# Moving the modulation weight blocks of a two-layer hybrid backbone, and loading x ahead of the first of them

## The chip, the cores and the metric

The kernel runs on all 8 cores of one Trainium2 chip, each core on its own share of the sequences, with no exchange between cores. The metric is the device time in microseconds (us) of the slowest core. Engines are TensorE (PE; its weight loads are PEld), VectorE (DVE), ScalarE (ACT), GpSimd (POOL) and SyncE (SP). POOL and SP issue the DMAs: POOL's carry the weight blocks and cast them from 32 bit to bf16 on the way, SP's carry everything else.

## The reference, cut to what matters

Two trunk layers. In each, a modulation vector of 6 x 1024 values per token class is a product of `silu(c)` with a 1024 x 6144 matrix. Its six parts shift, scale and gate the mixer and the MLP:

```
mod = silu(c) @ w_ada[l] + b_ada[l]
sh1, sc1, g1, sh2, sc2, g2 = split(mod, 6)
h = rmsnorm(x, norm1_g) * (1 + sc1) + sh1
x = x + g1 * mixer(h)        # retention, SSD (Mamba-2), RG-LRU side by side, then w_out
h = rmsnorm(x, norm2_g) * (1 + sc2) + sh2
x = x + g2 * conv_ffn(h)
```

Only `sh1` and `sc1` are needed before the mixer. `g1` is first needed where the output projection is added to x, `sh2`, `sc2` after that, `g2` at the end of the MLP.

## The kernel before, in words

Each core holds six segments of 256 tokens, in two groups: group 0 has four segments (1024 tokens), group 1 two. The program runs layer 0 group 0, layer 0 group 1, layer 1 group 0, layer 1 group 1. A group's stages are: retention (`pe_ret`: q, k, v and g projections, chunk states, then a loop of 12 windows `w` with scores and outputs, called the attention loop below), the middle (`pe_mid`: lru projection, z projection, lru gates, then 14 steps `x` of the xbc projection with a convolution on DVE), the SSD scan (`pe_ssdscan`: a state pass over 8 chunks, then one turn per chunk `c`), the output projection, and the MLP.

The modulation matrix is loaded in 12 blocks per layer, `("ada", 0)` to `("ada", 11)`, each 128 x 4096 values. `pe_ada` multiplies one of them with `scT` (32 small matmuls, L946). Blocks 0 to 3 make `sh1` and `sc1`, 4 and 5 `g1`, 6 to 9 `sh2` and `sc2`, 10 and 11 `g2`. The modulation is worked out in group 0's stages and serves both groups. `dve_mod` reads a range of blocks out of PSUM.

All weights pass through slots `wbuf`. The list `order` says in which order they are loaded, `used` in which order PE is done with them. A small planner gives each piece the slot that comes free first; in the mixer stages of group 0 there are three slots (0 to 2). `load_free(upto)` on POOL issues every next piece whose slot was last used by a piece of rank up to `upto`, and waits on POOL for PE to be done with that piece. So a piece in the list has to be used before the piece three places further on can be loaded, and a late piece holds up POOL.

Before the change, blocks 4 to 11 stand in group 0's retention: 4 after q, 5 after k, 6 and 7 after the chunk states, 8 to 11 at every third window of the attention loop. `dve_mod(l, 4, 12)` reads them at its end. Layer 1's blocks 0 to 3 stand in layer 0's scan at `c` = 1 to 4.

At the start of the program SP issues `cT`, `pk`, the first half of x (8 DMAs), the table `ctab`, the second half of x (8), then `flags`, `s0lru`, `pkf`, `cmat`, `rope` (cosines and sines, in rows of 256 B), the retention state, and the third part of x. POOL waits only for `pk`, and issues blocks 0 to 3 at once:

```
            q.wait_ge(*at("ld_pk", 1))
            load_next(q, e, 4)
            q.wait_ge(*at("ld_x01", 7))
            load_free(q, e, -1)
```

The first normalisation (`act_first`, `dve_norm`) needs both halves of x, and the scaling that writes `hT` (L1100) needs blocks 0 to 3. After it DVE waits for `cmat` (`dve_halo`) and for `rope` before it rotates the first q chunk (L1468).

Of the kernel before, what the change touches and what calls it, by code (L numbers as in the profile page):

```python
# [13 lines left out]
L = 2  # L14
# [121 lines left out]
def emit(known):  # L136
# [7 lines left out]
    s0ssd_d = din("s0_ssd", [L, 2, 128, 384])  # L144
# [14 lines left out]
    with ExitStack() as st:  # L159
# [47 lines left out]
        def layout0():  # L207
# [228 lines left out]
        ADA = dict(q=(4,), k=(5,), v=(6, 7), s=(8, 9, 10, 11))  # L436
# [6 lines left out]
        for l in range(L):  # L443
            ret0 = [p for n in ("q", "k", "v", "g") for p in mine(l, 0, (n,)) + ada(l, ADA.get(n, ()))] + ada(l, ADA["s"])
            rest = mine(l, 0, ("xbc", 0), ("xbc", 1)) + (ada(1, range(4)) if l == 0 else []) + mine(l, 0, *outs, *ups, ("dn", 0), ("dn", 1))
            order += ret0 + mine(l, 0, ("lru",), ("z",)) + rest
            used += ret0 + mine(l, 0, ("z",), ("lru",)) + rest
# [98 lines left out]
        def sp_program(e):  # L546
# [16 lines left out]
            for l, g, seg0, nseg in both:  # L563
# [13 lines left out]
                if g == 0:
                    q.wait_ge(*at("dve_ylru", l, g))
                for d in range(2 if g == 0 else 0):
                    e.dma_start(out=B.ssd.S0[:, d, :], in_=s0ssd_d[l, d]).then_inc(*tick("ld_s0", l, g, "ssd", d, by=16))  # L580
# [53 lines left out]
        def pe_ret(q, e, l, g, R, hT, nseg):  # L634
# [17 lines left out]
            for pi, nm in enumerate(("q", "k", "v")):  # L652
# [18 lines left out]
                if (l, g, nm) == (0, 0, "q"):  # L671
                    q.wait_ge(*at("dve_ada", 0, 0))
                for piece in ADA[nm] if g == 0 and nm != "v" else ():
                    pe_ada(q, e, l, piece, 7)
# [16 lines left out]
            for piece in ADA["v"] if g == 0 else ():  # L691
                pe_ada(q, e, l, piece, 7)
# [34 lines left out]
            for w in range(6 * ntb):  # L727
# [5 lines left out]
                if g == 0 and w % 3 == 2:  # L733
                    pe_ada(q, e, l, ADA["s"][w // 3], 7)
# [20 lines left out]
        def pe_mid(q, e, l, g, U, Z, hT, nseg):  # L755
# [17 lines left out]
            q.wait_ge(*(at("dve_ada", l, 4) if g == 0 else at("dve_ryt", *K, 3 * ntb - 1)))  # L773
# [49 lines left out]
            for x in range(7 * ntb):  # L823
# [44 lines left out]
        def pe_ssdscan(q, e, l, g, Z, nch):  # L868
# [3 lines left out]
            if g == 1:  # L872
# [36 lines left out]
            for c in range(nch):  # L909
# [5 lines left out]
                elif g == 1:  # L915
# [1224 lines left out]
```

## Time and profile before

| what | us |
|---|---|
| median of 3 runs (lowest, highest) | 1870.16 (1860.85, 1994.94) |
| the profiled execution, its own time | 1861.87 |
| its span, core 1, the slowest | 1860.3 |
| spans of the eight cores | 1835.8 to 1860.3 |
| busy PE, DVE, ACT, POOL in that span | 1431.0, 1237.7, 904.4, 377.6 |

The rows below are of core 1. In a row of the timeline, the first number is the start in us from the span's start, the second the duration, then engine, line of the kernel, operation, what it writes and reads, the number of instructions, and in brackets how long the engine sat idle before it and what ended that. No engine is busy all the time; what counts is which wait ends last in a stage.

### The profile page before, as it was taken

What the parts mean: (1) busy time and instruction counts of PE and PEld (TensorE: products, weight loads), DVE (VectorE), ACT (ScalarE), POOL (GpSimd) and SP (SyncE); (2) the same over time, 40 slices, a digit from 0 to 9 for tenths busy, and PEclk for the clock granted to TensorE, in tenths of its full rate; (3) what the DMA queues carried; (4) which work ended last, traced back from release to release, by engine and by line L of the source; (5) the groups of instructions that cost most, each with busy time, mean ns of one, the idle gap of its engine ahead of it and who ended that gap; (6) DMA issues with size and microseconds to landing.
All of it is one profiled execution on the core that took longest, in us unless ns stands there. A gap on an engine that the chain in (4) does not pass through costs nothing.

```text
span 1860.3 us, 29933 instructions; the slowest of 8 cores (1835.8 to 1860.3 us)
## 1 busy us (share of the span) xinstructions
PE 1431.0 (77%) x10338; PEld 945.2 (51%) x10338; DVE 1237.7 (67%) x1902; ACT 904.4 (49%) x1518; POOL 377.6 (20%) x410
## 2 busy tenths in 40 slices
PE   0666844776998988689895784467699898867987
PEld 0334532435886544348653453243588754533863
DVE  1676477837998346749865747874799934674874
ACT  1533663436555446345643367433655554633562
POOL 1442005710000200510034200571000020061000
PEclk9978976988999989799997897688899999978999
DMA  9967311363423331289736630105442334127965
GB/s 184 171 105 125 70 23 43 58 101 70 92 55 68 64 69 20 50 138 175 126 68 102 122 72 7 43 1 90 81 92 36 61 71 75 34 50 112 163 116 164
DMA packets 49956, 156.52 MB, mean 84 GB/s; under 512 B 13840, under 2 KB 21904, under 8 KB 40592
## 3 DMA queue, kind: packets, MB, share of 16 engines
q0 software_dynamic: 27072, 130.65, 41.0%
q1 hardware_dynamic: 22736, 23.96, 4.1%
q8 instruction: 86, 1.41, 0.3%
q14 instruction: 62, 0.51, 0.1%
HBM read 271.83 MB, written 13.39 MB: 153 GB/s over the span
## 4 chain that ended last, share of the span: by engine, by line
PE 35%; DVE 25%; issue 17%; DMA 8%; ACT 7%; POOL 5%; SPq 1%; DVEq 1%; POOLq 0%; ACTq 0%
PE psd L629 10%; DVE uacc L1835 10%; DMA wbuf<-wpk 6%; DVE actT L1825 5%; PE psd L998 4%; PE psd L893 4%; PE psd L666 2%; PE psd L833 2%; POOL X L1897 2%; PE psd L702 2%; PE psd L1023 2%; PE psd L769 2%; DMA xT<-xT 2%; DVE cacc L1587 2%; PE psd L778 1%
## 5 line engine op out<-in xcount | busy, mean ns | idle before, releaser
L1023 PE MATMUL psd<-h2T,wbuf 128*128 128x258 bf16 x4224 | 480.2, 275 | 33.6 <-DVE h2T L1556 28.9
L1023 PEld LDWEIGHTS psd<-h2T,wbuf 128*128 128x128 bf16 x4224 | 409.4, 98 | 105.0 <-issue 43.3
L504 POOL DMA_DIRECT2D wbuf<-wpk x168 | 90.0, 538 | 1156.7 <-PE psd L1023 495.5
L629 PE MATMUL psd<-actT,wbuf 128*128 128x512 bf16 x1056 | 243.1, 389 | 24.0 <-DVE uacc L1837 20.7
L1396 ACT ACTIVATE uacc<-psd,pk 128x512 f32<-128x512 f32 x264 | 195.8, 770 | 45.3 <-PE psd L1023 44.5
L1837 DVE SCALAR_TENSOR_TENSOR uacc<-psd,pk,uacc 128x512 f32<-128x512 f32 x264 | 198.2, 751 | 28.5 <-DVE uacc L1835 1.4
L1835 DVE SCALAR_TENSOR_TENSOR uacc<-psd,pk,uacc 128x512 f32<-128x512 f32 x264 | 196.6, 745 | 26.4 <-ACT uacc L1396 26.4
L1778 DVE SCALAR_TENSOR_TENSOR xT<-psd,modT,xT 128x512 f32<-128x512 f32 x96 | 71.8, 748 | 198.5 <-PE psd L629 115.4
L629 PEld LDWEIGHTS psd<-actT,wbuf 128*128 128x128 bf16 x1056 | 105.1, 100 | 152.8 <-issue 38.5
L1384 ACT ACTIVATE uacc<-uacc 128x512 f32<-128x512 f32 x132 | 83.4, 632 | 191.7 <-DVE uacc L1837 191.6
L893 PE MATMUL psd<-X,cmat 128*128 128x384 f32 x192 | 95.2, 656 | 39.9 <-POOL X L1897 39.9
L666 PE MATMUL psd<-wbuf,hT 128*128 128x384 bf16 x576 | 106.8, 336 | 18.2 <-ACT hT L1100 10.7
L1587 DVE SCALAR_TENSOR_TENSOR cacc<-psd,pk,cacc 128x512 f32<-128x512 f32 x126 | 92.7, 748 | 15.6 <-ACT cacc L1222 6.5
L998 PE MATMUL psd<-ycT,wbuf 128*128 128x512 bf16 x384 | 97.9, 408 | 5.7 <-ACT ycT L1332 5.7
L833 PE MATMUL psd<-hT,wbuf 128*128 128x259 bf16 x672 | 96.3, 307 | 2.8 <-ACT gi L1211 2.7
L1825 DVE TENSOR_TENSOR actT<-uacc,uacc 128x512 bf16<-128x512 f32 x132 | 90.1, 683 | 1.2 <-ACT uacc L1384 1.2
L893 PEld LDWEIGHTS psd<-X,cmat 128*128 128x128 f32 x192 | 47.2, 258 | 74.8 <-issue 65.5
L1897 POOL TENSOR_TENSOR X<-cmat,laT 128x768 f32<-128x768 f32 x48 | 77.2, 1627 | 37.7 <-PE psd L893 37.6
L666 PEld LDWEIGHTS psd<-wbuf,hT 128*128 128x128 bf16 x576 | 55.5, 101 | 52.7 <-issue 23.6
L833 PEld LDWEIGHTS psd<-hT,wbuf 128*128 128x128 bf16 x672 | 71.5, 109 | 19.6 <-issue 3.4
L1887 POOL TENSOR_TENSOR Vss<-XStok,dte 128x384 bf16<-128x384 bf16 x48 | 43.1, 922 | 134.4 <-DVE dte L1641 127.3
L998 PEld LDWEIGHTS psd<-ycT,wbuf 128*128 128x128 bf16 x384 | 39.5, 104 | 57.9 <-issue 18.7
(218 smaller groups left out, 2111.4 us busy)
## 6 DMA issues: line engine op xcount, KB each, us to landing
wbuf<-wpk POOLq DMA_DIRECT2D x72, 1024.0 KB, 14.7
wbuf<-wpk POOLq DMA_DIRECT2D x32, 704.0 KB, 8.0
wbuf<-wpk POOLq DMA_DIRECT2D x24, 768.0 KB, 8.2
wbuf<-wpk POOLq DMA_DIRECT2D x32, 256.0 KB, 6.1
xT<-xT SPq DMA_DIRECT2D x24, 256.0 KB, 22.2
yT<-yo SPq DMA_DIRECT2D x24, 256.0 KB, 2.1
o_ssd<-Sst SPq DMA_DIRECT2D x24, 192.0 KB, 2.0
wbuf<-wpk POOLq DMA_DIRECT2D x8, 512.0 KB, 7.7
```

Of the source, the lines that this page charges most:

```text
L629: ins = e.matmul(out=ps[bank][:, :], lhsT=wv[:, kc, :], rhs=bufs[g].actT[:, kc, tb * 512:(tb + 1) * 512], start=(kc == 0), stop=(kc == 21))
L666: ins = e.matmul(out=ps[i % 5][:, 0:384], lhsT=chunk(hT, kc, c), rhs=wv[:, kc, :], start=(kc == 0), stop=(kc == 7))
L833: ins = e.matmul(out=pair(pd[x % 3])[:, s2, 0:259], lhsT=wv[:, kc, (fc % 4) * 128:(fc % 4 + 1) * 128], rhs=hT[:, kc, 2 * p + s2, 0:259], s ...
L893: ins = e.matmul(out=ps[2 * own + half][:, 0:384], lhsT=STRICT[d], rhs=Z.X[:, d, 3 * half:3 * half + 3, :].rearrange("p a b -> p (a b)"), ...
L998: ins = e.matmul(out=ps[1 + i % 5][:, :], lhsT=wv[:, kc, :], rhs=B.ycT[:, kc, tb * 512:(tb + 1) * 512], start=(kc == 0), stop=(kc == 7))
L1023: ins = e.matmul(out=pair(pd[u % 4])[:, s2, 0:258], lhsT=wv[:, kc, j * 128:(j + 1) * 128], rhs=B.h2T[:, kc, 2 * p + s2, :], start=(kc == 0 ...
L1396: e.activation(out=ua[:], in_=pair(pd[u % 4])[:, :, 1:257], func=AF.Identity, scale=pk[:, l, wc:wc + 1], bias=pk[:, l, wb:wb + 1]).then_in ...
L1587: ins = e.scalar_tensor_tensor(out=ca[:], in0=x3[:, :, tap:tap + 256], scalar=pk[:, l, wc + tap:wc + tap + 1], in1=ca[:], op0=ALU.mult, op ...
L1825: e.tensor_tensor(out=B.actT[:, i // ntb, (i % ntb) * 512:(i % ntb + 1) * 512].rearrange("p (a b) -> p a b", a=2), in0=B.uacc[(2 * i + 1) ...
L1835: e.scalar_tensor_tensor(out=ua[:], in0=u3[:, :, 0:256], scalar=pk[:, l, wc:wc + 1], in1=ua[:], op0=ALU.mult, op1=ALU.add).then_inc(*tick( ...
L1837: e.scalar_tensor_tensor(out=ua[:], in0=u3[:, :, 2:258], scalar=pk[:, l, wc + 2:wc + 3], in1=ua[:], op0=ALU.mult, op1=ALU.add).then_inc(*t ...
L1897: ins = e.tensor_tensor(out=Z.X[:, d, :, :], in0=bc(TRI[d].unsqueeze(1), [128, 6, 128]), in1=bc(Z.la[:, d, c, :].unsqueeze(2), [128, 6, 12 ...
```

## The change

1. Blocks 4 to 11 leave group 0's retention. Blocks 4, 5, 6 go into the middle at steps x = 7, 10, 12 (`ADA_MID`), block 7 to the head of the scan, blocks 8 to 11 into the scan at c = 0 to 3, and layer 1's blocks 0 to 3 in layer 0's scan to c = 4 to 7 (`ADA_SCAN`). The lists `order` and `used` follow. `dve_mod(l, 4, 12)` becomes `dve_mod(l, 4, 8)` after the scan's state pass and `dve_mod(l, 8, 12)` after the scan. PE waits for the one at c = 0 and for the other before the output projection.
2. At the start POOL waits for `ctab` and issues block 0 alone, waits for the second half of x and issues blocks 1 to 3, waits for block 0 to land, and goes on with q and k.
3. The scan's carried-in state `S0s` gets a place of its own, and SP loads it once the lru gates are done, ahead of the wait for `dve_lst`.

```
-        ADA = dict(q=(4,), k=(5,), v=(6, 7), s=(8, 9, 10, 11))
+        ADA_MID = {7: 4, 10: 5, 12: 6}
+        ADA_SCAN = {l: ([(l, p) for p in range(8, 12)] + ([(1, p) for p in range(4)] if l == 0 else [])) for l in range(L)}
...
-            ret0 = [p for n in ("q", "k", "v", "g") for p in mine(l, 0, (n,)) + ada(l, ADA.get(n, ()))] + ada(l, ADA["s"])
-            rest = mine(l, 0, ("xbc", 0), ("xbc", 1)) + (ada(1, range(4)) if l == 0 else []) + mine(l, 0, *outs, *ups, ("dn", 0), ("dn", 1))
-            order += ret0 + mine(l, 0, ("lru",), ("z",)) + rest
+            ret0 = mine(l, 0, ("q",), ("k",), ("v",), ("g",))
+            rest = ada(l, range(7, 12)) + (ada(1, range(4)) if l == 0 else []) + mine(l, 0, *outs, *ups, ("dn", 0), ("dn", 1))
+            order += ret0 + mine(l, 0, ("lru",), ("z",), ("xbc", 0), ("xbc", 1)) + ada(l, range(4, 7)) + rest
...
+                if g == 0 and x in ADA_MID:
+                    q.wait_ge(*at("act_sm", *K))
+                    pe_ada(q, e, l, ADA_MID[x], 6)
...
-            q.wait_ge(*at("ld_pk", 1))
-            load_next(q, e, 4)
+            q.wait_ge(*at("ld_tab", 0))
+            load_next(q, e, 1)
             q.wait_ge(*at("ld_x01", 7))
+            load_next(q, e, 3)
+            q.wait_ge(*at("w3", 0))
             load_free(q, e, -1)
...
-                load_free(q, e, rank[l, g, ("xbc", 0)])
+                load_free(q, e, rank[(l, 0, ("ada", 7)) if g == 0 else (l, 1, ("xbc", 0))])
...
-                if K == (0, 0) and 3 <= c < 6:
-                    load_free(q, e, rank[1, 0, ("ada", c - 3)])
+                if g == 0 and 2 <= c < len(ADA_SCAN[l]) + 1:
+                    al, piece = ADA_SCAN[l][c - 2]
+                    load_free(q, e, rank[al, 0, ("ada", piece)])
```

What POOL issues from the start of layer 0's retention to its attention loop, before. A row of 128x4096 from `wpk` is a modulation block or lru or xbc 0, one of 128x3072 is q, k, v, g, z or xbc 1.

```order
L504 DMA wbuf_27_69<-wpk 128x3072
L504 DMA wbuf_28_70<-wpk 128x4096
L504 DMA wbuf_26_68<-wpk 128x3072
L1911 DMA lruw_54<-lruw 128x128 x16
L1914 DMA wdt_67<-wpk 128x48 x2
L1942 MEMSET Sbf_94 128x3072
L1852 MEMSET Vp_85 128x6144
L504 DMA wbuf_27_69<-wpk 128x4096
L504 DMA wbuf_28_70<-wpk 128x3072
L504 DMA wbuf_26_68<-wpk 128x4096
L504 DMA wbuf_27_69<-wpk 128x4096
L1861 TENSOR_TENSOR Vs_86<-Vtok_82,rend_59 128x384 x16
```

And the same stretch now:

```order
L507 DMA wbuf_27_69<-wpk 128x3072
L507 DMA wbuf_28_70<-wpk 128x3072
L507 DMA wbuf_26_68<-wpk 128x3072
L1917 DMA lruw_54<-lruw 128x128 x16
L1920 DMA wdt_67<-wpk 128x48 x2
L1950 MEMSET Sbf_94 128x3072
L1857 MEMSET Vp_85 128x6144
L507 DMA wbuf_27_69<-wpk 128x3072
L507 DMA wbuf_28_70<-wpk 128x4096
L1866 TENSOR_TENSOR Vs_86<-Vtok_82,rend_59 128x384 x16
```

Before, the rows are q, block 4, k, then block 5, v, block 6, block 7. Now they are q, k, v, then g and lru: four modulation blocks are gone from between the projections, and lru, which stood behind block 11, stands behind g.

PE from the chunk states (L689, now L688) into the attention loop, before:

```order
L689 MATMUL psd<-Vs_86,Ktok_84 128x256 x24
L946 MATMUL psd<-scT_50,wbuf_26_68 128x2 x32
L946 MATMUL psd<-scT_50,wbuf_27_69 128x2 x32
L702 MATMUL psd<-hT_77,wbuf_28_70 128x512 x48
L717 MATMUL psd<-QT_87,KTp_88 128x256 x8
L745 MATMUL psd<-Am_65_107,Vp_85 128x256 x4
```

Now:

```order
L688 MATMUL psd<-Vs_86,Ktok_84 128x256 x24
L699 MATMUL psd<-hT_77,wbuf_27_69 128x512 x48
L714 MATMUL psd<-QT_87,KTp_88 128x256 x8
L740 MATMUL psd<-Am_65_107,Vp_85 128x256 x4
```

Blocks 6 and 7 (`scT`) no longer stand between the states and the g projection. In the middle of the same group PE now has, around the steps x = 10 and 11 (L831 is the xbc projection, L818 the turning of an earlier step, L949 a modulation block):

```order
L818 MATMUL psd<-identb_48,BCT_142 128x128 x4
L949 MATMUL psd<-scT_50,wbuf_27_69 128x2 x32
L831 MATMUL psd<-hT_77,wbuf_26_68 128x259 x16
L818 MATMUL psd<-identb_48,BCT_142 128x128 x4
L831 MATMUL psd<-hT_77,wbuf_26_68 128x259 x16
```

Block 5 stands between the turning that follows step 10 and the projection of step 11, where before the two followed each other.

## Rows read from the trace of the kernel before

**Rows 1.** Spans and granted clock by core.
```profile
core 0: 1839.7 us, clock 0.897
core 1: 1860.3 us, clock 0.887
```

**Rows 2.** The start: timeline of POOL, ACT and DVE.
```profile
10.42 2.11 POOL L504 DMA_DIRECT2D wbuf<-wpk  x4 [2.44 <-DMA pk<-pk]
...
50.88 4.27 ACT L1093 ACTIVATE sq<-xT 128x512 bf16<-128x512 f32 x8 [19.52 <-DMA xT<-xT]
...
64.09 11.44 ACT L1100 ACTIVATE hT<-tmpx,modT,A 128x512 bf16<-128x512 f32 x16 [1.76 <-DVE A L1430]
...
75.94 0.56 DVE L1468 TENSOR_TENSOR rt<-psd,rope 128x384 f32<-128x384 f32 x1
```

**Rows 3.** DMA queues in 12-14, 26-30, 50-52 and 56-66 us, in this order.
```profile
q1 hardware_dynamic: 373, 0.68, 100.4%
...
q0 software_dynamic: 71, 0.57, 83.9%
q1 hardware_dynamic: 71, 0.20, 17.4%
...
q1 hardware_dynamic: 1677, 0.52, 113.9%
...
q0 software_dynamic: 214, 1.42, 92.0%
```

**Rows 4.** Layer 0 group 0, timeline of PE, its waits for weights.
```profile
103.15 1.46 PE L666 MATMUL psd<-wbuf,hT 128*128 128x384 bf16 x8 [2.23 <-DMA wbuf<-wpk]
...
133.18 13.50 PE L702 MATMUL psd<-hT,wbuf 128*128 128x512 bf16 x48 [4.45 <-DMA wbuf<-wpk]
...
177.17 0.99 PE L946 MATMUL psd<-scT,wbuf 128*128 128x2 bf16 x32 [2.42 <-DMA wbuf<-wpk]
...
184.70 10.03 PE L769 MATMUL psd<-hT,wbuf 128*128 128x259 bf16 x64 [3.71 <-DMA wbuf<-wpk]
```

**Rows 5.** Layer 1 group 0, timeline of PE, its waits for weights.
```profile
989.98 2.72 PE L666 MATMUL psd<-wbuf,hT 128*128 128x384 bf16 x8 [4.35 <-DMA wbuf<-wpk]
...
1023.72 11.99 PE L702 MATMUL psd<-hT,wbuf 128*128 128x512 bf16 x48 [5.11 <-DMA wbuf<-wpk]
...
1073.69 9.29 PE L769 MATMUL psd<-hT,wbuf 128*128 128x259 bf16 x64 [3.54 <-DMA wbuf<-wpk]
```

**Rows 6.** Layer 0 group 0, timeline of DVE.
```profile
105.30 0.56 DVE L1484 TENSOR_REDUCE vm<-psd 128x6 f32<-128x384 f32 x1 [2.42 <-ACT Vtok L1154]
...
144.92 0.56 DVE L1520 TENSOR_TENSOR KVs<-KVs,Sin 128x384 f32<-128x384 f32 x1
148.22 2.36 DVE L1537 TENSOR_TENSOR Am<-psd,rmask 128x1024 bf16<-128x1024 f32 x2 [2.75 <-PE psd L717]
```

**Rows 7.** Layer 1 group 0, timeline of DVE.
```profile
993.39 0.56 DVE L1484 TENSOR_REDUCE vm<-psd 128x6 f32<-128x384 f32 x1 [7.97 <-ACT Vtok L1154]
...
1037.25 2.36 DVE L1537 TENSOR_TENSOR Am<-psd,rmask 128x1024 bf16<-128x1024 f32 x2 [1.54 <-PE psd L717]
```

**Rows 8.** Chain that ended last, then busy time by stretch (PE, PEld, DVE, ACT, POOL, clock, DMA).
```profile
167.27 17.19 DMA wbuf<-wpk
...
175.00:184.70 9.70, 2.88 (x39) 1.73 (x40) 2.40 (x5) 1.92 (x3) 0.53 (x1) 0.50 1.00 146
```

**Rows 9.** Middle and scan of layer 0 group 0: DVE twice, then PE.
```profile
281.63 2.46 DVE L1587 SCALAR_TENSOR_TENSOR cacc<-psd,pk,cacc 128x512 f32<-128x512 f32 x3 [0.77 <-ACT cacc L1222]
...
295.51 0.95 DVE L1681 TENSOR_TENSOR Sst<-S0s,flags 128x768 f32<-128x768 f32 x1
...
337.25 4.43 PE L893 MATMUL psd<-X,cmat 128*128 128x384 f32 x8 [1.39 <-POOL X L1897]
```

**Rows 10.** DMA issues in 262-264 and 339-341 us: KB each, median us to landing.
```profile
wbuf<-wpk POOLq DMA_DIRECT2D x1, 1024.0 KB, 7.6
...
wbuf<-wpk POOLq DMA_DIRECT2D x2, 1024.0 KB, 12.3
```

More of the change, by code:

```diff
@@ L285, in layout0 @@
             Z.X = AR.alloc("X", [128, 2, 6, 128], F32)
+            assert AR.top <= ga
+            AR.release(yc + 3 * ntok * 2)
             Z.S0 = AR.alloc("S0s", [128, 2, 384], F32)
-            assert AR.top <= ga
+            assert AR.top <= yc + 6 * ntok * 2
             AR.release(first)
@@ L443, in emit @@
         for l in range(L):
-            ret0 = [p for n in ("q", "k", "v", "g") for p in mine(l, 0, (n,)) + ada(l, ADA.get(n, ()))] + ada(l, ADA["s"])
-            rest = mine(l, 0, ("xbc", 0), ("xbc", 1)) + (ada(1, range(4)) if l == 0 else []) + mine(l, 0, *outs, *ups, ("dn", 0), ("dn", 1))
-            order += ret0 + mine(l, 0, ("lru",), ("z",)) + rest
-            used += ret0 + mine(l, 0, ("z",), ("lru",)) + rest
+            ret0 = mine(l, 0, ("q",), ("k",), ("v",), ("g",))
+            rest = ada(l, range(7, 12)) + (ada(1, range(4)) if l == 0 else []) + mine(l, 0, *outs, *ups, ("dn", 0), ("dn", 1))
+            order += ret0 + mine(l, 0, ("lru",), ("z",), ("xbc", 0), ("xbc", 1)) + ada(l, range(4, 7)) + rest
+            used += ret0 + mine(l, 0, ("z",), ("lru",), ("xbc", 0)) + ada(l, range(4, 7)) + mine(l, 0, ("xbc", 1)) + rest
             dn = lambda k: [(l, 0, ("dn", k))]
@@ L574, in sp_program @@
                 sp_ret(q, e, l, g, B.ret, seg0, nseg)
+                if g == 0:
+                    q.wait_ge(*at("pe_gate", l, g, 15))
+                for d in range(2 if g == 0 else 0):
+                    e.dma_start(out=B.ssd.S0[:, d, :], in_=s0ssd_d[l, d]).then_inc(*tick("ld_s0", l, g, "ssd", d, by=16))
                 q.wait_ge(*at("dve_lst", l, g))
                 e.dma_start(out=olru_d[l, :, seg0:seg0 + nseg, :], in_=B.lru.lst[:]).then_inc(*tick("out_lru", l, g, by=16))
[L577 to L580, printed above, removed]
                 for n in range(1, nch, 2):
@@ L670, in pe_ret @@
                 M.note("pe_rp", "piece", wi)
[L671 to L674, printed above, removed]
             if g == 1:
@@ L690, in pe_ret @@
                 ins.then_inc(*tick("pe_rkv", *K, n))
-            for piece in ADA["v"] if g == 0 else ():
-                pe_ada(q, e, l, piece, 7)
             if g == 1:
@@ L732, in pe_ret @@
                     scores(w + 1)
-                if g == 0 and w % 3 == 2:
-                    pe_ada(q, e, l, ADA["s"][w // 3], 7)
                 if g == 1 and w == 2:
@@ L772, in pe_mid @@
             q.wait_ge(*at("act_rln", *K, 3 * ntb - 1))
-            q.wait_ge(*(at("dve_ada", l, 4) if g == 0 else at("dve_ryt", *K, 3 * ntb - 1)))
+            if K == (0, 0):
+                q.wait_ge(*at("dve_ada", 0, 0))
+            elif g == 1:
+                q.wait_ge(*at("dve_ryt", *K, 3 * ntb - 1))
             for c in range(nch):
@@ L871, in pe_ssdscan @@
             own, kvp, cb, so = scan_banks(g)
-            if g == 1:
+            if g == 0:
+                pe_ada(q, e, l, 7, 6)
+            else:
                 q.wait_ge(*at("dve_res2", l, 0, 10))
@@ L914, in pe_ssdscan @@
                     q.wait_ge(*at("dve_st", *K, c - 1, 0))
-                elif g == 1:
-                    q.wait_ge(*at("dve_res2", l, 0, 11))
+                else:
+                    q.wait_ge(*(at("dve_ada", l, 4) if g == 0 else at("dve_res2", l, 0, 11)))
                 for d in range(2):
@@ L935, in pe_ssdscan @@
                     turn(c - 1)
-                if K == (0, 0) and 1 <= c < 5:
-                    pe_ada(q, e, 1, c - 1, 1)
+                if g == 0 and c < len(ADA_SCAN[l]):
+                    pe_ada(q, e, *ADA_SCAN[l][c], 1)
             turn(nch - 1)
@@ L1542, in dve_ret @@
             normed(3 * ntb - 1)
-            if g == 0:
-                dve_mod(q, e, l, 4, 12, 7)
         def dve_edges(q, e, hT, nseg):
@@ L1712, in attend @@
                 ins.then_inc(*tick("dve_As", *K, c))
+            if g == 0:
+                dve_mod(q, e, l, 4, 8, 6)
             attend(0)
@@ L1811, in dve_program @@
                     dve_mod(q, e, 1, 0, 4, 1)
+                if g == 0:
+                    dve_mod(q, e, l, 8, 12, 1)
                 for i in range(8 * ntb):
```

4 lines of the change are left out of this document (2 added, 2 removed).

## The prediction

> **What bounds the kernel now.** I read the spans of the cores first: the odd cores are the late ones, core 1 the latest, core 0 next to it 20.6 us shorter at nearly the same clock [rows 1]. So the end is set by something that the two do not share equally. The timeline of TensorE (PE) shows it: in group 0's retention the idle times ended by a landing of `wbuf` stand between the projections, once on core 1 for nearly every weight piece [rows 4, 5]. The chain of waits agrees: it runs for 17.19 us through one weight transfer into the lru projection, and in the last 9.7 us of that the DMA engines are busy all the time while PE works 2.88 us, at half clock [rows 8]. Elsewhere the end is not set by weights: in the middle PE and VectorE (DVE) alternate, in the scan PE waits for POOL's `X` [rows 9], and at the start everything waits for x [rows 2]. DVE's rows tell how much of PE's waiting can be got back, since DVE is the next one late [rows 6, 7]. Taken by stage, the bound is DMA in retention of group 0, PE with DVE behind it in the middle, POOL and PE in the scan.
>
> The sum is made against the profiled execution, 1861.87 us, of which the span is 1860.3. The median of the runs shown is 8.3 above it and their lowest 1.0 below, so the profiled one lies near the low end of the runs.
>
> **Part 1, retention of layer 0.** Four blocks of 1 MB no longer stand between the projections. The v projection waited 2.23 us for its weights, and DVE, which drives this stretch with its rotations and has its own idle of 2.42 us there, waits for v's result [rows 4, 6]. Without the wait DVE's chain is 2.4 us earlier; the PE time of blocks 4 and 5 (0.99 us by the row of block 11) was beside DVE's work and gives nothing. The g projection waited 4.45 us and had blocks 6 and 7 ahead of it, so its start could come 4.45 + 2 x 0.9 = 6.3 us earlier, from 133.2 to about 124 when v's 2.4 is counted; it takes 13.50 us and would be done at 138 [rows 4]. But the attention loop needs DVE's state chain, whose last operation ends at 144.92 + 0.56 = 145.5 us [rows 6], and that moves by 2.4 only, to 143.1. The first product of scores then starts on DVE at 143.1 and not at 148.22: 5.1 us gained, and DVE is what is late next. In the loop block 11 with its wait took 2.42 + 0.99 = 3.4 us, the lru projection waited 3.71, and of the 2.8 us of blocks 8 to 10 I count 1, as PE has other gaps there (bounds 0 and 2.8). 5.1 + 3.4 + 3.7 + 1 = **13.1 us**.
>
> **Retention of layer 1.** v waited 4.35 us, and DVE stood idle for 7.97 [rows 5, 7]. Behind the wait v's first eight matmuls took 2.72 us where layer 0's took 1.46 [rows 4, 5]; I expect the chunk at the faster pace once PE doesn't stop ahead of it, and add 1.5, so DVE's chain gains 9.5. DVE's last state operation ended at 1037.25 - 1.54 = 1035.7 [rows 7]; it would end at 1026.2, so the loop starts 11.0 us earlier. g's wait of 5.11 goes into that. The loop gains 3.4 + 1 as before and lru's wait of 3.54 [rows 5]: 11.0 + 4.4 + 3.5 = **18.8 us** .
>
> **Clock.** The 9.7 us up to lru have a granted clock of 0.50 in layer 0, the lower of its two levels, 1.2 GHz [rows 8]; lru's 64 matmuls then take 10.03 and 9.29 us in the two layers [rows 4, 5]; the g projection's 48 matmuls of 512 columns took 13.50 and 11.99. By columns, 64 x 259 against 48 x 512, at g's faster pace lru would take 11.99 x 16.6 / 24.6 = 8.1 us. So up to 1.9 and 1.2 us can come back with the wait. Against it, PE now reaches the loop with 5 to 6 us of waiting for DVE, where it had g's wait before, and may fall to the half clock there, at up to 3 us per layer. I take 0, and keep +3 and -6 for the range.
>
> **The middle.** Blocks 4, 5, 6 are 32 small matmuls each, 0.99 us [rows 4]. Block 5 comes right ahead of step 11's projection, and there DVE's convolution had 0.77 us of idle on the step's first product [rows 9], so nothing hides it: 0.9 us per layer, -1.8 in all. Blocks 4 and 6 stand where DVE is behind PE, block 7 where PE waits for the scan's first `Vss`; 0 for each. POOL's queue is the risk. Behind PE's use of block 5, at 279 us, POOL issues block 7's load, and it waits there for PE to be done with block 7 before it makes `Vss`, at 290.8 until now. A lone block of 1 MB lands in 7.6 us [rows 10], at 287: hidden by 2 to 3 us. If it lands in 15, `Vss` is 5 us late, per layer.
>
> **The scan.** Eight blocks in layer 0, four in layer 1, 0.94 to 0.99 us each. PE waits for POOL's `X` in each turn, 1.39 us in a turn that held a block already [rows 9], so block and wait share one gap: 0. Each block is issued about one turn and a half, 15 to 16 us, ahead of its use, against 7.6 us alone and 12.3 for two in a row [rows 10]. The `dve_mod` ahead of the first turn is 0.3 us; the ones ahead of the output projection are 1 to 2 us while PE waits for the last turn's `syc` of ScalarE anyway: 0.
>
> **The carried-in state.** DVE's operation that reads `S0s` has no wait for a DMA before it [rows 9]; an earlier load gives 0.
>
> **Part 2, the start.** Before, ScalarE squared the second half of x from 50.88 us after a wait of 19.52 for it, started `hT`'s scaling at 64.09, and DVE its first rotation at 75.94 [rows 2]. Four blocks were issued at 10.42, ahead of that half. While only SP's queue moves, 0.68 MB go in 2 us [rows 3], 0.34 MB per us: x's first MB is in by about 16 us, `ctab` by 19. Now block 0 is issued there, its first packets come some 3 us later, and where both queues have work each gets as many packets as the other (71 and 71) [rows 3]. The last part of x therefore shares its time with block 0's 7.3 us, and x is whole at about 31 us (bounds 25 and 32) against 50.9. Blocks 1 to 3 are issued at that point. From about 34 us they move at the weights' own pace, 1.42 MB in 10 us [rows 3]: 3 x 1.05 / 0.142 = 22 us, so block 3 is in at 56 (50 to 58). The sum of blocks 0 to 3 is what `hT` then waits for, +2.5 for the modulation's readout: 58.5 against 64.1, 5.6 us gained and not 20. That is the trade of this part: x comes 20 us earlier, block 3 no earlier than its bytes allow.
>
> What is late next is the tail of SP's queue. `cmat` and `rope` are 1152 and 2048 rows of 256 to 512 B behind x. Alone they go at 1677 packets in 2 us, beside weights they share turn by turn [rows 3], at 71 in 4 us, or 18 per us. In the 3 us between x and blocks 1 to 3 most of them pass; what is left over moves at 18 per us, and a remainder of 700 takes 39 us, to 70 or 75, where the first rotation stood at 75.94 [rows 2]. I take 5 us of the 5.6 and keep -1 to +9 for the range.
>
> The Trainium skill, "DMA: Bandwidth & Descriptors", section "Queues, rings and completion order", says that an engine goes round between the queues that have work and drains a whole packet, of some 9 to 17 descriptors, from one before it turns to the next. The trace shows the turns, with 71 packets of one queue against 71 of the other [rows 3], though not small rows taken by the dozen. By the page's figure the small rows would come about ten times sooner than I assume, and the start would give its full 5.6 us or more, a total of 1828; the first rival below holds that case.
>
> **Sum.** 5 + 13.1 + 18.8 - 1.8 = 35.1 us, 1861.9 - 35.1 = 1826.8. The runs shown reach from 1.0 under the profiled execution to far above it; I add 2 for a median of the new kernel and forecast **1829**. Against the median of 1870.16 that is 2.2%, and about 2% is what a measurement of this kernel can tell from no change: the bar stands at 1832.8, 4 us above the forecast.
>
> **The rivals.**
> - *The start gives more, and the clock comes back.* SP's small rows pass in the gap ahead of blocks 1 to 3 at the 840 per us that they make alone [rows 3], those blocks come at 50 and not 56, and lru runs at the pace of g: 4 to 6 us for the one, up to 3 for the other, and the idle PE of the loop costs nothing: 1812 to 1822. For it: idle PE ahead of lru is what its half clock follows. Against: the equal turns of the queues. 0.15.
> - *The tail of SP's queue or a cold PE eats a good part.* `rope` lands at 75 or later, so the start gives -1 to 0, and the loop starts at half clock in both layers, 6 us: 35.1 - 5 - 6 = 24, 1838 with the 2 of the median; up to 10 more if the even cores, which stand 20.6 us lower [rows 1] and so have less waiting to lose, pay for the same things and come out latest: 1838 to 1848. 0.20.
> - *The middle holds POOL.* Block 7 lands in 15 us and not 7.6, `Vss` is 5 us late in both layers, and part of the stall that retention lost comes back: 1835 to 1848. For it: POOL waits for a load that it has itself just issued. Against: nothing else is in the queue then. 0.09.
> - *The scan runs at the pace of its loads, and the kernel is slower.* Each turn needs a block issued 15 to 16 us before. Cover ends when a block takes longer than that; the price is then the difference, in each of twelve turns. From 35.1 / 12 = 2.9 us over, a landing of about 19 us, all of the gain is gone; at 22 us it is 12 x 6 = 72 more than forecast, 1901, and at 23 it is 1913. Two in a row land in 12.3, and a third kind of traffic, the states that SP writes and reads, would have to add half as much again. 0.04.
> - *The forecast's own terms,* between their bounds, 1820 to 1838: 0.52.
>
> **How the numbers follow.** The likeliest case gives 1829. The range leaves out the lowest tip of the first rival and all of the last, and holds the second and third whole: **1813 to 1848**. Faster by over 2% means under 1832.8: the first rival and three quarters of the forecast's own, 0.15 + 0.38 = 0.53. Slower by over 2%, 0.04 at most; within 2% the rest, 0.43.
>
> **What the changed kernel's profile would show.** At the start: squares of x's second half near 31 us, `hT` near 58 with a wait for block 3, the first rotation at 70 to 72; if that wait is ended by `rope`, the tail was starved. In retention: no wait for `wbuf` ahead of v, g and lru in group 0 of either layer, DVE's idle ahead of v gone, and the first scores on DVE right behind the last state operation. Around step 11: DVE's idle grown from 0.77 to about 1.7. Ahead of the scan: `Vss` as far behind the xbc steps as before; if POOL's wait on block 7 stands there, the third rival is it. In the scan: turns of the same length, PE's waits ended by `X` and not by `wbuf`. The prediction is wrong if blocks 8 to 11 wait in the scan, if the even cores, which had little to gain, end up the latest above 1840, or if the g projection runs past DVE's state chain.

## The result and the profile after

The changed kernel takes 1840.4 us, the median of 4 runs (1838.41 to 1841.11). Against the kernel before on the same chip it is 0.9864 of its time, with a 95% interval of 0.982 to 0.9908. The ratios leave out executions slowed by a lower clock on one die, as the one of 1994.94 behind the median of 1870.16 was, so they are closer to 1 than a ratio of the medians shown. The profiled execution went from 1861.87 to 1838.41 us, 23.5 less, where the prediction's sum had 35.1. On two more chips the ratio was 0.9895 (0.9871 to 0.9919) and 0.9894 (0.9872 to 0.9915). So the change gains about 1.1 to 1.4%. The forecast was 1829; 1840.4 lies in the range given, 1813 to 1848, but the forecast cut of 41 us from the median shown, 2.2%, was too large.

The spans of the cores, to be set beside [rows 1], say where to look first:

```profile
core 0: 1834.0 us, clock 0.890
core 1: 1832.2 us, clock 0.881
core 2: 1834.8 us, clock 0.895
core 3: 1825.3 us, clock 0.889
core 4: 1834.5 us, clock 0.892
core 5: 1828.8 us, clock 0.883
core 6: 1836.9 us, clock 0.886
core 7: 1828.5 us, clock 0.889
```

Core 1, the latest before, lost 28.1 us and is in the middle now. Core 0 lost 5.7, and an even core, core 6, which lost 4.8 (from 1841.7), ends last. The four odd cores, late before, lost 28 to 31 us each, the four even ones 1 to 6.

The start on core 1, timelines of POOL, ScalarE (ACT) and DVE, in the order of [rows 2]:

```profile
19.21 0.53 POOL L507 DMA_DIRECT2D wbuf<-wpk  x1 [11.23 <-DMA ctab<-ctab]
32.23 2.64 POOL L507 DMA_DIRECT2D wbuf<-wpk  x5 [12.49 <-DMA xT<-xT]
...
31.78 4.27 ACT L1096 ACTIVATE sq<-xT 128x512 bf16<-128x512 f32 x8 [10.54 <-DMA xT<-xT]
...
60.55 11.40 ACT L1103 ACTIVATE hT<-tmpx,modT,A 128x512 bf16<-128x512 f32 x16 [17.33 <-DVE A L1433]
...
72.37 0.56 DVE L1471 TENSOR_TENSOR rt<-psd,rope 128x384 f32<-128x384 f32 x1
```

x is whole at 31.8 us, as worked out, and `hT` then waits 17.33 us for block 3; it starts at 60.5, two us later than forecast. The first rotation comes 3.6 us earlier than in [rows 2]. On cores 4, 5 and 7, `hT` was earlier (57.3 to 58.8) and `rope` was the last to come. Core 4's DVE:

```profile
73.19 0.56 DVE L1471 TENSOR_TENSOR rt<-psd,rope 128x384 f32<-128x384 f32 x1 [3.88 <-DMA rope<-rope]
```

Group 0's retention on core 1, PE in layer 0, PE in layer 1, then DVE in both, to be set beside [rows 4 to 7]:

```profile
122.03 11.68 PE L699 MATMUL psd<-hT,wbuf 128*128 128x512 bf16 x48
...
170.42 5.52 PE L764 MATMUL psd<-hT,wbuf 128*128 128x259 bf16 x48
...
993.34 12.90 PE L699 MATMUL psd<-hT,wbuf 128*128 128x512 bf16 x48
...
1041.89 5.52 PE L764 MATMUL psd<-hT,wbuf 128*128 128x259 bf16 x48
...
123.59 4.39 DVE L1521 TENSOR_TENSOR Sin<-Sin,rcd 128x384 f32<-128x384 f32 x1 [8.46 <-ACT KVs L1170]
...
140.11 0.56 DVE L1523 TENSOR_TENSOR KVs<-KVs,Sin 128x384 f32<-128x384 f32 x1
140.59 2.35 DVE L1540 TENSOR_TENSOR Am<-psd,rmask 128x1024 bf16<-128x1024 f32 x2
```

No row of g or lru has a wait for `wbuf` any more, and the first scores stand right behind DVE's last state operation, which the prediction named as what is late next. Between the first q and the first xbc, PE's idle time ended by `wbuf` was 7.8 and 10.3 us (layers 0 and 1) on the even cores of before and 12.7 and 16.8 on the odd ones; now it is none on all eight. The first 48 matmuls of lru take 5.52 us, full clock.

The attention loop of layer 0 begins otherwise than before. PE on core 1, the first product with `Am`, now and then before:

```profile
141.95 1.01 PE L740 MATMUL psd<-Am,Vp 128*128 128x256 bf16 x4 [6.37 <-DVE Am L1540]
...
149.59 0.60 PE L745 MATMUL psd<-Am,Vp 128*128 128x256 bf16 x4 [1.04 <-DVE Am L1537]
```

PE has stood idle for 6.37 us, and the same four matmuls take 1.01 us instead of 0.60: the granted clock is 0.53 in 140 to 145 us, where it was 1.00 in 145 to 155 us of the kernel before. In layer 1 it is 0.67 and 0.65 in 1010 to 1020 us, against 1.00 in 1035 to 1045 before.

The middle and the scan's state pass on core 1, DVE and then POOL:

```profile
265.70 2.46 DVE L1588 SCALAR_TENSOR_TENSOR cacc<-psd,pk,cacc 128x512 f32<-128x512 f32 x3 [2.27 <-ACT cacc L1225]
...
279.59 0.95 DVE L1682 TENSOR_TENSOR Sst<-S0s,flags 128x768 f32<-128x768 f32 x1
...
289.14 0.96 DVE L1698 TENSOR_TENSOR Sst<-psd,Sst 128x768 f32<-128x768 f32 x1 [0.17 <-DVE Sst L1695]
292.33 1.29 DVE L1695 TENSOR_TENSOR Sst<-Sst,smT 128x768 f32<-128x768 f32 x1 [2.23 <-DMA o_ssd<-Sst]
...
268.45 0.53 POOL L507 DMA_DIRECT2D wbuf<-wpk  x1 [5.85 <-PE psd L949]
270.26 0.53 POOL L507 DMA_DIRECT2D wbuf<-wpk  x1 [1.28 <-PE psd L831]
272.00 0.53 POOL L507 DMA_DIRECT2D wbuf<-wpk  x1 [1.21 <-PE psd L949]
```

The row at 281.63 of [rows 9] had 0.77 us of idle, its successor has 2.27: block 5 is paid for, at 1.5 and not 0.9. The row at 292.33 is new. DVE waits there for `o_ssd<-Sst`, a write of the state to memory that SP issues after every second step; a step may not overwrite a buffer before its write is done. POOL issued blocks 8, 9 and 10 at 268 to 272, 3 MB, and the writes now stand in their company. The DMA issues in 284 to 288 us of the changed kernel say what such a write takes:

```profile
o_ssd<-Sst SPq DMA_DIRECT2D x2, 192.0 KB, 5.9
```

And those in 295 to 312 us of the kernel before:

```profile
o_ssd<-Sst SPq DMA_DIRECT2D x6, 192.0 KB, 2.0
```

Read from the timelines of all eight cores, stage by stage (means in us; a stage runs from its first PE operation to the next one's; "retention, lru, z" ends where the lru gates begin, "xbc" holds these gates too, "state pass" is from the first product with `Vss` to the first with `X`, and "scan" from there to the end of the last product with `X`):

| stage | before, even / odd cores | after, even / odd cores |
|---|---|---|
| start, to the first q | 69.4 / 70.1 | 66.3 / 65.3 |
| retention, lru, z; layer 0 group 0 | 128.9 / 135.5 | 124.4 / 124.8 |
| the same, layer 1 group 0 | 129.4 / 137.1 | 120.0 / 120.0 |
| xbc, layers 0 and 1 | 86.6, 86.5 / 86.6, 86.7 | 88.1, 87.9 / 87.9, 88.1 |
| state pass, layers 0 and 1 | 19.9, 19.9 / 19.9, 19.9 | 23.1, 21.7 / 22.9, 21.2 |
| scan, layers 0 and 1 | 56.3, 55.4 / 56.6, 56.1 | 54.5, 56.6 / 52.6, 57.6 |

Retention gave 10.7 + 17.1 = 27.8 us on odd cores and 4.5 + 9.4 = 13.9 on even ones. Of this the state pass took back 5.0 on even and 4.3 on odd cores, and xbc 2.9 and 2.7.

### The profile page after: what moved, and what is told of

It is laid out like the page before. It is cut to its first block, busy times and chain, and to the rows that moved or that the text cites. A ratio compares the mean times of both kernels' runs of the same rounds, so it can differ in the third digit from the quotient of the medians.

```text
span 1836.9 us, 29894 instructions; the slowest of 8 cores (1825.3 to 1836.9 us)
## 1 busy us (share of the span) xinstructions
PE 1419.9 (77%) x10290; PEld 941.3 (51%) x10338; DVE 1241.7 (68%) x1904; ACT 901.7 (49%) x1518; POOL 381.4 (21%) x410
## 4 chain that ended last, share of the span: by engine, by line
PE 33%; DVE 30%; issue 19%; ACT 7%; DMA 5%; POOL 3%; DVEq 1%; SPq 1%; another core or an unknown queue 0%; ACTq 0%; POOLq 0%
DVE uacc L1840 10%; PE psd L632 10%; DVE actT L1830 5%; DMA wbuf<-wpk 4%; PE psd L1001 4%; PE psd L896 3%; PE psd L831 2%; PE psd L669 2%; PE psd L1026 2%; PE psd L764 2%; DVE cacc L1588 2%; POOL X L1902 1%; PE psd L776 1%; DVE As L1712 1%; DVEq L105 1%
## 5 line engine op out<-in xcount | busy, mean ns | idle before, releaser
L632 PE MATMUL psd<-actT,wbuf 128*128 128x512 bf16 x1031 | 237.0, 387 | 27.3 <-DVE actT L1830 22.2
L1842 DVE SCALAR_TENSOR_TENSOR uacc<-psd,pk,uacc 128x512 f32<-128x512 f32 x264 | 198.2, 751 | 28.1 <-DVE uacc L1840 0.9
L831 PE MATMUL psd<-hT,wbuf 128*128 128x259 bf16 x672 | 95.5, 306 | 3.4 <-ACT gi L1214 2.7
L831 PEld LDWEIGHTS psd<-hT,wbuf 128*128 128x128 bf16 x672 | 71.6, 109 | 20.9 <-issue 4.3
L1049 ACT ACTIVATE sq<-xT 128x512 bf16<-128x512 f32 x48 | 30.2, 630 | 77.8 <-DVE xT L1781 77.8
```

Source lines behind the costliest of these rows:

```text
L632: ins = e.matmul(out=ps[bank][:, :], lhsT=wv[:, kc, :], rhs=bufs[g].actT[:, kc, tb * 512:(tb + 1) * 512], start=(kc == 0), stop=(kc == 21))
L831: ins = e.matmul(out=pair(pd[x % 3])[:, s2, 0:259], lhsT=wv[:, kc, (fc % 4) * 128:(fc % 4 + 1) * 128], rhs=hT[:, kc, 2 * p + s2, 0:259], s ...
L1842: e.scalar_tensor_tensor(out=ua[:], in0=u3[:, :, 2:258], scalar=pk[:, l, wc + 2:wc + 3], in1=ua[:], op0=ALU.mult, op1=ALU.add).then_inc(*t ...
```

## The experiments

Nine further kernels ran, the held loads and the changed kernel more than once. Durations of stages are means over the eight cores of each profile, worked out like those of the table above. Times are compared on one chip: the first four below on one, three more and the changed kernel on a second, the held loads, two more and the changed kernel on a third.

**The moved blocks without the new start.**

```diff
-            q.wait_ge(*at("ld_tab", 0))
-            load_next(q, e, 1)
-            q.wait_ge(*at("ld_x01", 7))
-            load_next(q, e, 3)
-            q.wait_ge(*at("w3", 0))
+            q.wait_ge(*at("ld_pk", 1))
+            load_next(q, e, 4)
+            q.wait_ge(*at("ld_x01", 7))
```

> The changed kernel with the start of the kernel before: POOL issues blocks 0 to 3 as soon as pk is there. If the start is worth what the starts of the first q projection say (66 against 70 us), this is 3 to 5 us slower than the changed kernel, 1843 to 1845, with the first q at 69.5 to 70 on all cores and retention 119 to 125 us long on even and odd cores alike. If the four blocks issued early help the later weights (their bytes are out of the way sooner), layer 0's retention is shorter by 1 to 3 and the whole is within 2 us of the changed kernel.

0.993 (0.9893 to 0.9967) of the kernel before. The first q stood at 69.5 us, retention of layer 0 took 123.1, of layer 1 119.6. In the changed kernel on three chips the first q is at 65.8 to 67.2 and retention of layer 0 takes 124.0 to 124.6. So the blocks alone give the whole gain of retention, and by the stages the start adds 3.2 less 1.1, some 2 us. The times can't show that, as the changed kernel was not run on this chip. About the median of 1859.35: on this chip the MLP of layer 0's second group ran at a lower granted clock, on four cores in this kernel's profile and on all eight in those of the late `S0s` and the held loads below, and its up projection takes 93.3 us there instead of 78.8 to 81.6.

**The new start without the moved blocks** (the kernel before, with the opposite of that edit).

> The kernel before with the new start alone. The theory that retention of layer 0 is bound by its weight bytes says that an earlier hT is waited out: the weights of q and k come later by the same bytes, the v and g projections wait as much longer, and the time stays within 2 us of before, 1859 to 1862. If the start's gain goes through, it is 3 to 5 us, 1855 to 1858. In both cases layer 1 is as before, 130 us of retention on even cores and 137 on odd ones.

0.9984 (0.9943 to 1.0025): no change that can be told, though the interval would hold a gain of up to 10 us. The first q is 4.8 us earlier (64.9), and retention of layer 0 takes 136.3 where it took 132.2, so 4.1 of the 4.8 us are lost again inside it. Not all of that is weights: on five cores the first rotation waits 2.2 to 6.3 us for `rope`, 2.4 us over all eight, while PE's idle time ended by `wbuf` grows by 0.9, from 10.2 to 11.1. That the rest is the weight bytes too is not shown. And layer 1, which was to stay as before, did not: its retention took 130.1 us where it took 133.1, all of it on odd cores (130.7 for 136.9); why, no run shows.

**S0s loaded late, in its old place.**

```diff
-                if g == 0:
-                    q.wait_ge(*at("pe_gate", l, g, 15))
-                for d in range(2 if g == 0 else 0):
-                    e.dma_start(out=B.ssd.S0[:, d, :], in_=s0ssd_d[l, d])...
                 q.wait_ge(*at("dve_lst", l, g))
                 e.dma_start(out=olru_d[l, :, seg0:seg0 + nseg, :], in_=B.lru.lst[:])...
+                if g == 0:
+                    q.wait_ge(*at("dve_ylru", l, g))
+                for d in range(2 if g == 0 else 0):
+                    e.dma_start(out=B.ssd.S0[:, d, :], in_=s0ssd_d[l, d])...
```

> The changed kernel with S0s loaded where it was before, in its old place and behind dve_lst and dve_ylru. By the prediction's term it is worth 0: DVE's first operation of the state pass has no wait for it, and the time is 1840. The rival: the load now runs beside the weight blocks 8 to 10 and takes 5 to 10 us instead of 2.5, so DVE waits 1 to 5 us for it ahead of the pass in each layer, and the time is 2 to 8 us above the changed kernel; the earlier load is then what keeps the moved blocks from costing more.

1.0039 (1.0002 to 1.0076) of the kernel before. The low clock had a share in this, as it stood in the MLP of all eight cores of the profile; the stages tell the two apart. The state pass takes 33.1 and 32.2 us, 20.9 more than in the changed kernel, whose mean span is 16.8 below that of the kernel before: the whole gain is gone by this alone. DVE on core 1:

```profile
293.53 0.96 DVE L1680 TENSOR_TENSOR Sst<-S0s,flags 128x768 f32<-128x768 f32 x1 [13.83 <-DMA S0s<-s_ssd]
```

And the landing times of that load in this kernel (shortest, median, longest of four):

```profile
DMA to landing us min/median/max: 13.8/15.9/18.4
```

In the kernel before they were 2.4, 2.5 and 2.9. The third part, which the prediction put at 0 since DVE had no wait there, is worth 10 us a layer as soon as the blocks stand where they stand now: 33.1 - 23.0 and 32.2 - 21.4.

**The loads held back during the state pass.** Blocks 9 and 10 are issued behind POOL's last `Vss`.

```diff
-                load_free(q, e, rank[(l, 0, ("ada", 7)) if g == 0 else (l, 1, ("xbc", 0))])
+                load_free(q, e, rank[(l, 0, ("ada", 6)) if g == 0 else (l, 1, ("xbc", 0))])
...
-            if g == 1:
-                load_free(q, e, rank[l, 0, ("dn", 5)])
+            load_free(q, e, rank[l, 0, ("ada", 7) if g == 0 else ("dn", 5)])
```

> The changed kernel, but POOL issues the loads of blocks 9 and 10, which it issued right ahead of its first Vss, only behind its last Vss, in both layers. Theory W (writes behind loads): the scan's state pass, 21.0 us on every core before and 21.7 to 24.1 in the changed kernel, is longer because SP's writes of Sst, for which DVE waits, share the DMA engines with those loads; it goes back to 21.0 to 21.3 in both layers, and the kernel gains 4 to 5 us, about 1835. Theory P (POOL): the pass is longer since POOL's work stands at another place beside it; then it stays at 22 to 24 and the time at 1840. Against both: the blocks come later, and if the scan of layer 0 then waits for block 9 or 10, the gain is smaller by that wait.

0.9902 (0.9871 to 0.9934), 1850.96. The state pass took 20.3 us on every core in both layers (the expectation counts about 1 us more to it than the table does, 21.0 for 19.9 before). But the median did not show it, as the lower clock of this chip stood on all cores of its profile. Five us of that MLP on core 0, PE, PEld, DVE, ACT, POOL, clock, DMA share, GB/s:

```profile
840.00:845.00 5.00, 5.00 (x41) 4.11 (x39) 4.23 (x7) 2.28 (x4) 0.00 (x0) 0.81 1.00 179
```

In the changed kernel on core 0:

```profile
840.00:845.00 5.00, 5.00 (x47) 4.35 (x46) 4.69 (x8) 2.85 (x4) 0.00 (x0) 1.00 0.91 170
```

So the held loads were set beside the changed kernel on another chip, and the changed kernel was run on a further one.

> The changed kernel once more, unchanged, so that the others of this call have it on the same chip. Nothing is claimed of it but that its stages repeat: first q at 63 to 69 us, the state pass 21.7 to 24.1 long against 21.0 before, and the stretch of granted clock 0.8 in the MLP of layer 0 group 1, which the earlier versions showed on some or all cores, on some of its cores too.

> The changed kernel a third time, for the comparison on this chip. Nothing is claimed but that it repeats: 0.986 to 0.990 of the kernel before.

> The held loads a second time, beside the changed kernel on the same chip. The state pass is 20.3 us against 22 to 24 in both layers, and over all cores the mean span is 4 to 5 us below that of the changed kernel. The rival says that the time which the pass gives back is lost again in the scan, since blocks 9 and 10 come later: then the scan of layer 0 is 2 us or more longer and the mean span the same.

The changed kernel took 1843.54 on the second chip and 1843.35 on the third. Its stages repeated, but the lower clock in the MLP, which was expected too, stands in neither profile. The held one took 1834.49 on the third chip, at 0.9858 (0.9843 to 0.9873) against 0.9894 (0.9872 to 0.9915). The two intervals touch; over all cores and runs compared the mean span was 1829.3 against 1833.2, 3.9 less; the passes gave 22.7 + 20.7 - 2 x 20.3 = 2.8 in the profiles of this chip. POOL and DVE on core 1:

```profile
293.59 1.12 POOL L507 DMA_DIRECT2D wbuf<-wpk  x2
...
291.18 0.99 DVE L1695 TENSOR_TENSOR Sst<-Sst,smT 128x768 f32<-128x768 f32 x1 [0.24 <-DVE Sst L1698]
```

The step that waited for the write waits no more, and the writes in 284 to 288 us land in 2.3 us (median) where they took 5.9. The scan of layer 0 did not pay for it: 53.8 us against 55.2. Nothing but the time of two loads was changed, POOL's first `Vss` still waits for `dte` and not for POOL, and DVE's wait for the write is gone, so the loads beside SP's writes are shown to be the cause of the longer pass. This is the fastest kernel of the study, together with the one on block 0 below, which can't be told from it.

**Starts.** First, all four blocks issued when `ctab` has landed:

```diff
             q.wait_ge(*at("ld_tab", 0))
-            load_next(q, e, 1)
-            q.wait_ge(*at("ld_x01", 7))
-            load_next(q, e, 3)
-            q.wait_ge(*at("w3", 0))
+            load_next(q, e, 4)
+            q.wait_ge(*at("ld_x01", 7))
```

> The changed kernel with all four blocks 0 to 3 issued when ctab has landed, and q and k when x is whole. The prediction's theory of the start: the four blocks' own bytes, 22 us and more, set hT's start, so without the pause of 3 us ahead of blocks 1 to 3 hT starts about 3 us earlier, 55 to 58; but SP's 3200 small rows behind x then never have the engines for themselves and go packet for packet with the weights, so cmat and rope land later than 75 and DVE's first rotation waits 5 us or more for them: slower than the changed kernel by 3 to 15 us. Rival: small rows are taken by the dozen in each turn; then they land in time, the first rotation is at 68 to 70, and the kernel is 3 us faster.

1846.16, 0.9914 (0.9889 to 0.9939) against the changed kernel's 0.9895: the intervals overlap, so neither the loss of 3 us and more nor the rival's gain is shown by the times. In the profile the first q is 5.9 us earlier than in the changed kernel on that chip and retention of layer 0 takes 6.9 more; the earlier `hT` was given away again, on all eight cores. ACT and DVE on core 2:

```profile
53.74 11.41 ACT L1103 ACTIVATE hT<-tmpx,modT,A 128x512 bf16<-128x512 f32 x16 [10.34 <-DVE A L1433]
...
67.97 0.27 DVE L1555 TENSOR_TENSOR hT<-hT,flags 128x24 bf16<-128x24 bf16 x1 [4.84 <-DMA cmat<-cmat]
...
74.57 0.56 DVE L1471 TENSOR_TENSOR rt<-psd,rope 128x384 f32<-128x384 f32 x1 [6.11 <-DMA rope<-rope]
```

Without a pause for themselves SP's small rows come at 68 and 74 us. The DMA queues in 40 to 50 us of the same core (packets, MB, share of 16 engines) show why:

```profile
q0 software_dynamic: 224, 1.66, 98.8%
q1 hardware_dynamic: 223, 0.02, 3.1%
```

POOL's queue moved 224 packets of 7 KB on average, and SP's 223 packets of under 100 B: one small row for one row of weights, however small it is. Equal counts alone would also come out if both queues took a dozen per turn; in the order in which the packets start in this stretch, though, the two queues alternate, with never more than three packets of one in a row. So the rival in which small rows pass by the dozen per turn is out. Then the same with SP issuing the small rows ahead of x's second half (the block of `flags` to `cmat` and `sp_rope(q, e, 0)` moved up behind `ctab`):

> As the one before, and SP issues flags, s0lru, pkf, cmat and rope behind ctab and ahead of x's second half. The rows then mostly pass while POOL's first packets are on their way. If the theory of the start holds, rope has landed long before the first rotation on every core, hT starts at 56 to 58, the first q is at 62 to 64 on all cores, and the kernel is 2 to 4 us faster than the changed one. If x's second half is pushed out too far by it (beyond 45 us), hT starts behind x and the gain is 0 or less.

1852.89, 0.9943 (0.9924 to 0.9962): slower than the changed kernel. The gain expected did not come, and the condition in the expectation's last sentence did. ACT on core 2:

```profile
57.69 4.27 ACT L1095 ACTIVATE sq<-xT 128x512 bf16<-128x512 f32 x8 [35.70 <-DMA xT<-xT]
...
70.89 11.40 ACT L1102 ACTIVATE hT<-tmpx,modT,A 128x512 bf16<-128x512 f32 x16 [1.76 <-DVE A L1432]
```

The rows did not slip through; x stood behind them and came at 57.7, and the first q moved from 67 to 76. And the two edits together, this start with the held loads:

> rows_first and the held loads together: first q at 62 to 64 and a state pass of 20.3 us from its first product to X in both layers, against 22 to 24 in the changed kernel. 2 to 4 us and 4 to 5 us add up, as the two lie in different stages: 6 to 9 us faster than the changed kernel. If the kernel is held by one core's clock rather than by its stages, the median moves by less.

1845.72, 0.9915 (0.9888 to 0.9943), where 6 to 9 us less than the changed kernel were expected and none came. The start lost 9 us again; the state pass was 20.3 and 20.6. The mean span is 1839.5 against the 1844.1 of that start alone, so the held loads give 4.6 us here.

Last, block 0 as POOL's third DMA, at 2.7 us, with the held loads:

```diff
             e.dma_start(out=onesb[:], in_=cmat_d[4])...
+            load_next(q, e, 1)
             e.memset(ap=bufs[0].ret.KTp[:], constant=0.0)
-            q.wait_ge(*at("ld_tab", 0))
-            load_next(q, e, 1)
             q.wait_ge(*at("ld_x01", 7))
             load_next(q, e, 3)
-            q.wait_ge(*at("w3", 0))
```

> The held loads, and another start: POOL issues block 0 as its third DMA, at 3 us, while little else is in the queues, and blocks 1 to 3, q and k when x is whole. The theory of the start (hT waits for the bytes of the blocks, x for weight packets beside it) says: x is whole at about 25 and not 32, blocks 1 to 3 have landed by 50, hT starts at 51 to 54 against 57 to 63, the first q is at 57 to 60. Of SP's small rows 700 or more are left when the blocks' packets begin, so that the first rotation may wait for rope, until 66 to 72, against 71 to 75 in the changed kernel. Gain over the held loads alone: 2 to 6 us. The rival: block 0 in front delays pk, x's first half and ctab by as much as it takes, and nothing is gained.

1836.67, 0.9862 (0.9845 to 0.9878), beside 0.9858 of the held loads alone: the same. The mean spans are 1827.7 and 1829.3. The expectation of `hT` at 51 to 54 was wrong. Core 1's ACT:

```profile
30.14 4.27 ACT L1096 ACTIVATE sq<-xT 128x512 bf16<-128x512 f32 x8 [4.53 <-DMA xT<-xT]
57.80 11.40 ACT L1103 ACTIVATE hT<-tmpx,modT,A 128x512 bf16<-128x512 f32 x16 [16.43 <-DVE A L1433]
```

x is hardly earlier than in the changed kernel (30.6 us against 31.0 over all cores), and blocks 1 to 3 are still issued only then: block 0 seems only to have changed places with the part of x that it delays. But no core waited for `rope`. The last one also waits for it ahead of blocks 1 to 3 (`q.wait_ge(*at("ld_rope", 0, 1))` behind the wait for x):

> As early0, but POOL also waits for rope to land before it issues blocks 1 to 3. Then no core waits for rope at its first rotation. The rows take 3 to 5 us alone, so the blocks and hT come that much later than in early0: hT at 54 to 58, first q at 60 to 64, first rotation at 66 to 70. It beats early0 where rope was late there, by up to 3 us, and loses 1 to 3 where it was not.

1839.29, 0.9876 (0.9862 to 0.9891). The interval overlaps that of the one before it; the mean span is 4.5 us longer (1832.2 against 1827.7), with the first q at 68 to 72 us. The wait cost more than the 3 us allowed for it, 5 us at the first q (69.9 against 65.0), and there was nothing left for it to save.

## Why the prediction was right or wrong

**The path of core 1, by the prediction's terms.** Read from the same milestones as the table: start -3.6 for -5; retention of layer 0 -12.9 for -13.1; of layer 1 -18.8 for -18.8; xbc +0.6 and +2.4 for +0.9 each; state pass +2.4 and +2.4 for 0; scan -1.6 and +3.0 for 0; the rest -2.0. Together -28.1, where the sum had -35.1. The mechanism of retention held as told: the weight waits ahead of v, g and lru are gone, DVE's state chain is what is late next. That the two sums met so closely is in part luck. Counted from the first q, the loop starts 4.1 us earlier in layer 0 and 10.5 in layer 1 (5.1 and 11.0 in the sum), and the time from there to lru fell by 6.7 and 6.8 (8.1 and 7.9). What was missing came back behind lru's start, 2.2 and 1.5 us, by a term that the prediction took at nothing: the clock. It did both things that the prediction held possible, full speed for lru, and half speed at the loop's start (0.53 in 140 to 145 us), and the two about cancelled. The four terms given for layer 0 add up to 13.2, not 13.1, and the second rival's 1838 is without the 2 us of the median, 1840 with them; neither slip changes the forecast.

**The step that failed** is the first: "the sum is made against the profiled execution", that is, against core 1, as if the rest would follow. Of the 11.6 us between the sum's 35.1 and the 23.5 measured, 4.7 are this: core 6 ends at 1836.9 and core 1 at 1832.2. The other 7.0 are missing on core 1 itself, 4.8 of them in the state pass. [Rows 1] showed that core 0 had 20.6 us less, and the part on the bound said that the two did not share the weight waits equally. The sum should have been worked out once more on core 0, whose waits could give less. The even cores gained 13.9 us in retention where the odd ones gained 27.8, and lost as much as they did in the state pass. After the change the slowest core is one that had little to lose. (Even and odd are those of the profile; over the runs it is one core of each pair, not always the odd one.) Landing times of 1 MB in 70 to 140 us of the kernel before say it plainly, core 0 and then core 1:

```profile
wbuf<-wpk POOLq DMA_DIRECT2D x5, 1024.0 KB, 8.3
```

```profile
wbuf<-wpk POOLq DMA_DIRECT2D x5, 1024.0 KB, 11.2
```

**The second** is "an earlier load gives 0" for the carried-in state, and that the sum has no term at all for the state pass. The zero was read off a DVE row without a wait, and the rows of the pass had no wait for a DMA either. They were free because no load was issued beside them (in 295 to 312 us SP's six writes stand alone), and the change put 3 MB there. SP's writes went from 2.0 to 5.9 us, which costs 3.9 to 4.6 us of mean span by the two comparisons with the held loads, and `S0s`, loaded late, went from 2.5 to 15.9 (medians). Part 3 is not worth 0 but about 10 us a layer, and part 1 costs that much without it. The prediction did name the states that SP writes, in the last rival, but had the loads wait for them and not the other way round. Block 5's term was 0.9 and measured 1.5 on core 1.

**The start** was right in its mechanism and too large by 1.4 us: x at 31.8 (31), `hT` at 60.5 (58.5). Rope was late on three cores of eight, by 1.1 to 3.9 us, as its second rival had it; on core 1 the rows passed in the gap, 2599 packets of SP's queue in 31 to 35 us.

**The rivals.** That the rows are starved or PE is cold: much of it came true. Its time of 1838 to 1848 holds the result, by its own last reason, even cores that have less waiting to lose; `rope` was late on three cores, and the loop did start at the lower clock, at a price of 1.4 and 1.1 us rather than 3 a layer, if all that the loop gained too little is put down to it, which no run held apart. The sign named for it, an even core that ends last, came too, in the profile at 1836.9 and not above 1840. That the start gives more: no. The Trainium skill ("DMA: Bandwidth & Descriptors", "Queues, rings and completion order") has a DMA engine drain a whole packet of typically 9 to 17 descriptors from one queue before it turns to the next. The trace differs, and the measurement decides: single packets of the two queues alternate, 223 small ones for 224 of weights. The prediction drew too much from that figure: with a dozen per turn for both queues the counts would have been equal as well, and the small rows no faster for it. That the middle holds POOL: no; on core 1 POOL waited 1.21 us for block 7 and then 2.37 more for `dte`, so the block was hidden. That the scan runs at the pace of its loads: no; PE's idle time in layer 0's scan on core 1 was 10.9 us for `X`, none for `wbuf`.

## What to carry to other kernels

Work out a sum on the slowest core and on the fastest, since once a wait is gone that one core has and its neighbour hasn't, the neighbour may end last. When loads are moved to a place where the queues were empty, list every small transfer on any queue that is needed there: rows without a wait say only that the place was quiet. A fix may be as small as issuing two large loads after the small writes and not before.

## What the hardware showed that I had not expected

Of cores 2i and 2i + 1, one ends late in the kernel before and the other does not. Over 9 compared runs of it (36 pairs) the two stood 19.1 us apart on average, the even one later in 23, and in 35 of the 36 exactly one of the two took more than 1848 us; in the changed kernel on the same chip they stood 8.3 apart. In the profile the late one's weights land later (1 MB in 11.2 us, against 8.3), so the two seem to share something on the way of their loads; what, no run shows. With the new start alone core 6 was the later one of its pair, 1853.2 to 1838.5, and 1 MB took it 11.1 us where core 7 had 9.3. What decides which one loses is open.

A transfer of 192 KB that takes 2.0 to 2.5 us alone took 5.9 us as a write and 13.8 to 18.4 as a read, behind or beside three loads of 1 MB. And the granted clock stayed at 0.81 for some 150 us of an MLP in which PE was busy nearly all the time, in the profiles of all four kernels on the first chip of the experiments (on two to eight cores) and in no other profile; its up projection alone takes 13 us and more longer on such a core, more than most of what was compared here, so mean spans over cores and profiles by stage were needed to see 4 us.
